# First-sweep transposes of a convolution trunk moved from TensorE to DMA

### What does this kernel compute?

```
h = concat([meta, x])                       # (4, 16+8192, 1024)
hn = rmsnorm(h, norm_g[0])                  # layer A: short convolution
bg, cg, xv, z = split(hn @ a_w_in)          # 1024 -> 4 x 2048
h = h + (silu(z) * bg * conv3(cg * xv)) @ a_w_out
hn = rmsnorm(h, norm_g[1])                  # layer B: Conformer convolution
ua, ub, z = split(hn @ b_w_in)              # 1024 -> 3 x 2048
v = silu(layernorm(conv31(ua * sigmoid(ub))))
h = h + (silu(z) * v) @ b_w_out
return rmsnorm(h, final_g)[:, 16:]
```

### Which lines change?

The eight transposes of a block and their eviction are gone, with the bank that they took in the rotation. In their place SyncE issues, for each block, eight transposing DMAs of 128 positions by 128 channels, from XN in SBUF to HN in SBUF. They stand ahead of the load of a later x block in SyncE's program. The tile's first projections wait for the DMAs' semaphores, one for each of the three XN buffers, and VectorE waits on the same semaphore before it writes an XN buffer again.

```diff
-ABANKS = a_banks()      # xv, cg, [tr], z, bg, [tr] of each unit
+ABANKS = [(kind, u) for u in range(NUA) for kind in ("xv", "cg", "z", "bg")]
...
-            def transposes(b):
-                e.wait_ge(s_xn, b + 1)
-                n = BLKS[b][1]
-                bank = trbank(bank_for("tr", b), n)
-                for kc in range(KC):
-                    ins = e.transpose(out=bank[:, kc, :], in_=XN[b % 3][0:n, kc * 128:(kc + 1) * 128], identity=IDB[0:n, 0:n])
-                ins.then_inc(s_tr, 1)
...
                 if u < 2 * NT and u % 2 == 0:
-                    e.wait_ge(s_hn, TILES[t][-1] + 1)
+                    for b in TILES[t]:
+                        e.wait_ge(d_hn[b % 3], 16 * KC * (b // 3 + 1))
                 proj_a(u, "xv", 0)
                 proj_a(u, "cg", 1)
-                if u < 2 * NT and 2 * u in SLOT_BLK:
-                    transposes(SLOT_BLK[2 * u])
                 proj_a(u, "z", 2)
                 proj_a(u, "bg", 3)
-                if u < 2 * NT and 2 * u + 1 in SLOT_BLK:
-                    transposes(SLOT_BLK[2 * u + 1])
...
-            def evac1(b):
-                o, n = BLKS[b]
-                e.wait_ge(s_tr, b + 1)
-                e.activation(out=HN[:, :, o:o + n], in_=trbank(a_bank("tr", b), n), func=AF.Copy).then_inc(s_hn, 1)
...
                 if b >= 3:
-                    e.wait_ge(s_tr, b - 2)
+                    e.wait_ge(d_hn[b % 3], 16 * KC * (b // 3))
...
+            def turn(b):
+                o, n = BLKS[b]
+                e.wait_ge(s_xn, b + 1)
+                for kc in range(KC):
+                    e.dma_start(out=HN[:, kc, o:o + n], in_=XN[b % 3][0:n, kc * 128:(kc + 1) * 128],
+                                transpose=True).then_inc(d_hn[b % 3], 16)
+
             def around(k):
-                if k + 1 in SLOT_BLK and SLOT_BLK[k + 1] + XNB < NBLK:
-                    load_x(SLOT_BLK[k + 1] + XNB)
+                if k + 1 in SLOT_BLK:
+                    turn(SLOT_BLK[k + 1])
+                    if SLOT_BLK[k + 1] + XNB < NBLK:
+                        load_x(SLOT_BLK[k + 1] + XNB)
```

More of the change, by code:

```diff
@@ L48 @@
         SLOT_BLK[4 * (_t - 1) + _i] = _b
[L51 to L60, removed]
-ABANKS = a_banks()
+ABANKS = [(kind, u) for u in range(NUA) for kind in ("xv", "cg", "z", "bg")]
 NAB = len(ABANKS)
@@ L226, in build_nc @@
         s_xn = sem("s_xn")
-        s_tr = sem("s_tr")
-        s_hn = sem("s_hn")
+        d_hn = [sem(f"d_hn{i}") for i in range(3)]
         s_pa = sem("s_pa")
@@ L272, in a_bank_done @@
             kind, n = ABANKS[i]
-            of = {"xv": s_xv, "cg": s_pc, "z": s_sz, "bg": s_v, "tr": s_hn}[kind]
+            of = {"xv": s_xv, "cg": s_pc, "z": s_sz, "bg": s_v}[kind]
             return of, n + 1
@@ L427, in pe_program @@
             e.wait_ge(s_cst, 1)
-            for k in range(-4, 0):
-                transposes(SLOT_BLK[k])
             for u in range(NUA):
@@ L478, in square1 @@
                 e.activation(out=JK1[0:n, :], in_=XS[b % XNB][0:n, :], func=AF.Square, accum_out=SSQ[0:n, b:b + 1]).then_inc(s_ssq, 1)
-            def evac1(b):
-                o, n = BLKS[b]
-                e.wait_ge(s_tr, b + 1)
-                e.activation(out=HN[:, :, o:o + n], in_=trbank(a_bank("tr", b), n), func=AF.Copy).then_inc(s_hn, 1)
             def around(k):
-                if k in SLOT_BLK:
-                    evac1(SLOT_BLK[k])
                 if k + 3 in SLOT_BLK:
@@ L929, in pool_program @@
                         if t == 3:
-                            e.wait_ge(s_tr, NBLK)
+                            for k in range(3):
+                                e.wait_ge(d_hn[k], 16 * KC * (NBLK // 3))
                         h = t - 3
```

### What did one profiled run look like?

The page is one execution under the profiler, slowest core; times in us unless marked ns, Lnnn a source line. Parts: engine busy times, 40 slices in busy tenths (PEclk is TensorE's granted clock), DMA queues, the critical chain, the costliest instruction groups (busy, mean ns, idle before and its releaser), DMA issues.

```text
span 2263.7 us, 35536 instructions; the slowest of 8 cores (2230.7 to 2263.7 us)
## 1 busy us (share of the span) xinstructions
PE 2173.9 (96%) x11328; PEld 1077.2 (48%) x11328; DVE 1338.4 (59%) x1919; ACT 695.1 (31%) x1147; POOL 349.1 (15%) x436
## 2 busy tenths in 40 slices
PE   5999999999999999999999799999999999999998
PEld 3454545454545454544444355555555544444443
DVE  5775666665656666523333365656666549777773
ACT  4641111111111111122222233333333455444441
POOL 3310000000000000000000123232323301221112
PEclk9999999999999999988899899999999999999999
DMA  8615320204242201386672455455444366565544
GB/s 204 173 49 95 76 56 20 56 22 74 45 70 48 47 20 50 100 204 180 176 208 68 85 134 124 122 138 121 122 120 120 108 201 179 150 189 167 170 128 149
DMA packets 154984, 258.53 MB, mean 114 GB/s; under 512 B 11728, under 2 KB 114288, under 8 KB 152112
## 3 DMA queue, kind: packets, MB, share of 16 engines
q1 hardware_dynamic: 137472, 184.93, 28.7%
q0 software_dynamic: 17328, 71.31, 15.6%
HBM read 192.99 MB, written 88.24 MB: 124 GB/s over the span
## 4 chain that ended last, share of the span: by engine, by line
PE 83%; DVE 5%; DMA 4%; issue 3%; SPq 2%; POOL 1%; ACT 1%; DVEq 0%; ACTq 0%; POOLq 0%
PE D L307 39%; PE D L356 17%; PE D L326 11%; PE D L394 6%; PE D L420 5%; PE D L374 3%; DMA UR<-U 2%; POOL RS L859 1%; DVE CVB L760 1%; SPq L1023 1%; SPq L1035 1%; DMA XS<-xin 1%; DVE CVB L765 1%; DVE OB L781 1%; PE D L339 1%
## 5 line engine op out<-in xcount | busy, mean ns | idle before, releaser
L307 PE MATMUL D<-HN,WA 128*128 128x512 bf16 (+2 forms) x4608 | 898.8, 357 | 8.4 <-ACT HN L483 5.5
L307 PEld LDWEIGHTS D<-HN,WA 128*128 128x128 bf16 x4608 | 449.7, 98 | 446.3 <-issue 11.6
L356 PE MATMUL D<-HN,WAB 128*128 128x512 bf16 (+3 forms) x2304 | 474.1, 361 | 0.4 <-DVE U L708 0.4
L356 PEld LDWEIGHTS D<-HN,WAB 128*128 128x128 bf16 x2304 | 209.9, 98 | 219.1 <-issue 3.9
L326 PE MATMUL D<-WOA,GT 128*128 128x512 bf16 (+1 forms) x1056 | 260.4, 410 | 0.0
L394 PE MATMUL D<-HN,WZ 128*128 128x512 bf16 x1024 | 227.6, 381 | 19.6 <-ACT SZB L549 16.1
L708 DVE SCALAR_TENSOR_TENSOR U<-SG,D 128x512 bf16<-128x512 f32 (+3 forms) x144 | 90.9, 631 | 228.8 <-PE D L356 208.3
L666 DVE SCALAR_TENSOR_TENSOR AA<-PC,PAR,AA 128x512 f32<-128x512 f32 (+2 forms) x288 | 200.4, 696 | 31.4 <-DVE AA L662 1.8
L657 DVE TENSOR_TENSOR PC<-D,XV 128x512 f32<-128x512 f32 (+2 forms) x144 | 91.6, 636 | 207.3 <-PE D L307 206.9
L907 POOL TENSOR_TENSOR ACC<-ACC,CVS 128x1024 f32<-128x1024 f32 x64 | 150.7, 2355 | 395.5 <-DVE CVS L731 395.5
L859 POOL TENSOR_TENSOR RS<-MS,CST 128x1 f32<-128x1 f32 (+1 forms) x98 | 105.2, 1073 | 662.6 <-DVE MS L628 662.6
(11 more groups left out here) (67 smaller groups left out, 1621.2 us busy)
## 6 DMA issues: line engine op xcount, KB each, us to landing
CVd<-CVS SPq DMA_DIRECT2D x64, 512.0 KB, 3.5
CVB<-CVd SPq DMA_DIRECT2D x128, 256.0 KB, 3.8
UR<-U SPq DMA_DIRECT2D x256, 64.5 KB
XS<-xin SPq DMA_DIRECT2D x32, 512.0 KB, 5.0
XR<-xin SPq DMA_DIRECT2D x32, 512.0 KB, 5.7
H2d<-H SPq DMA_DIRECT2D x32, 512.0 KB, 6.4
OB<-H2d POOLq DMA_DIRECT2D x32, 512.0 KB, 6.3
out<-OB POOLq DMA_DIRECT2D x32, 512.0 KB, 3.7
```

The lines of the kernel that those rows point to most:

```text
L307: ins = e.matmul(bank, lhsT=WA[j % 4][:, wi, kc, :], rhs=HN[:, kc, TOFF[t]:TOFF[t] + TLEN[t]], start=(kc == 0), stop=(kc == KC - 1))
L356: ins = e.matmul(bank, lhsT=WAB[j % 4][:, h, kc, :], rhs=b_view(j, t, HNP[:, kc]), start=(kc == 0), stop=(kc == KC - 1))
```

### How long did it take before?

| | before |
|---|---|
| time, median of 3 | 2245.79 us (2244.45 to 2489.55) |
| profiled execution's own time | 2265.31 us |
| its span, slowest core | 2263.7 us (cores 2230.7 to 2263.7) |
| TensorE matmul busy | 2173.9 us, 96% |
| VectorE, ScalarE busy | 1338.4 us (59%), 695.1 us (31%) |
| chain that ended last | PE 83%, DVE 5%, DMA 4%, issue 3%, SyncE queue 2% |
| HBM read, written | 192.99 MB, 88.24 MB |

### What happened to the run time?

The kernel now needs 10.2% more time.

The kernel after takes 2475.19 us (median) against 2245.12 us before, 1.102 times as long, with a 95% interval of 1.1004 to 1.1035: 230 us slower. The profiled execution's slowest core spans 2473.7 us.

The account below looks back on a forecast made before the run. TensorE waiting for HN in the first sweep was to bound the kernel, behind SyncE's issues (30 us late) or the DMA engines (90 us late). Taking 65 us of loss, it predicted 2310 us, range 2245 to 2450.

Parts of the forecast that it names:

- the place: The first of eight sweeps over the tokens, roughly the first 155 us; later sweeps find HN complete.
- the right wait, TensorE for HN: In the first sweep TensorE would wait for HN, taken as 65 us of loss.
- SyncE's issues: First sweep: 264 transposing DMAs at 0.57 us cost 150 us; with loads, stores and first block it ends 30 us late.
- The other term: First sweep: 33,024 packets at 76 ns take 156 us of all DMA engines; with 93 us of work, some 90 us late.
- loss of 65 us: First sweep: the net loss taken, with estimates of 30 us late by issue and 90 us late by DMA engines.
- 20 us to win: First sweep: 13 us of TensorE's transposes and perhaps 5 to 8 us of waits removed; about 2226 us if transposes are fast.
- a wait for landings at each tile: Before each tile the last block's landing stands where the eviction stood; 2245 us with this latency even if transposes are fast.

### Why was the prediction wrong?

The forecast was 2310 us, in a range of 2245 to 2450; measured were 2475.19 us. The direction and the place were right, the size was not.

- **Main cause.** The 264 transposing DMAs stand in a row in SyncE's queue, and each holds it for 1.23 us whatever it carries, with starts 1.27 us apart: 264 x 1.27 = 335 us, where TensorE needed about 150 us for the whole first sweep. The sweep's last tile, waiting for its part of the turned input HN, began at 385 us in place of 152 us; these 233 us make the 230 us of loss. With one DMA of 128 x 1024 in place of eight of 128 x 128 the hold stayed at 1.24 us, and the kernel took 2280.86 us. With halves, twice the instructions and the same bytes, it took 2795.04 us, 1.25 us for each added instruction. With the 256 DMAs behind the first block left plain, the turning left out, each took 0.62 us of the queue and the last tile began at 234 us. So 151 of the 233 us go with the transposing kind. Why a transposing DMA holds the queue twice as long as a plain one, no run shows.
- **The step that failed.** The prediction named the right wait, TensorE for HN, and SyncE's issues as one of two possible limits behind it, but priced a transposing issue by the one row of a plain DMA issue (0.57 us), and came to 150 us for the 264. The measured pitch is 2.2 times that. With 1.27 us the same sum, 14 us to the first block, 335 us, and 22 us of loads and stores, gives 371 us. Most of the 14 us from there to 385 us are a first block at 15.7 us, one wait of 7.7 us of SyncE for a normalised block in XN, and the 2.4 us in which the last DMA landed. No row of the kernel before had a transposing DMA, so nothing bore out 0.57 us as the price of one; the prediction took it all the same.
- **The other term was too large.** The prediction's second price took each of the 33,024 rows of 256 bytes for a packet at the queue's mean of 76 ns, 156 us of all DMA engines. The queue did gain 178944 - 137472 = 41472 packets, 33,024 and 32 for each of the 264 DMAs. But up to the start of the sweep's last tile, on core 6, before (to 152 us) and after (to 385 us), its row reads

```profile
q1 hardware_dynamic: 7104, 19.43, 41.4%
...
q1 hardware_dynamic: 48288, 27.73, 27.4%
```

so its packets took 0.414 x 152 = 63 us of all engines and then 0.274 x 385 = 105 us: some 43 us more, not 156. A mean over packets of 1.3 KB doesn't price short ones. The DMA engines were at 0.32 while SyncE issued, so they did not bind in this kernel. The prediction's loss of 65 us, between what the two prices gave (30 and 90 us), hid that only the queue mattered.
- **The gain was given back, as the prediction warned.** It had 20 us to win if transposes were cheap, or nothing with a wait for landings at each tile. With one plain copy a block in place of the transposing DMAs, the turning left out, the kernel stood at 1.002 times the one before (0.9963 to 1.0077), and the last tile of the first sweep began 14 us later on core 6. The 13 us of transposes did leave TensorE, but its first projections began at 38.21 us in place of 27.65, and a DMA's landing of 3.9 us in the median stood before each tile where a ScalarE eviction of 1.03 us had.
- **What the clock did.** In the kernel after, the stretches from 75 to 360 us had a mean granted clock of 0.61 to 0.67, between TensorE's two levels of 1.2 and 2.4 GHz; TensorE waited 17 to 33 us before each tile there. It cost little, since TensorE was waiting for SyncE. In the run with one plain copy a block the clock was 0.84 from 75 to 100 us, and the 64 matmuls of a tile took up to 16.8 us where they had taken 13.8.

The Trainium skill, page "DMA: Bandwidth & Descriptors", section "Rules for kernel authors", advises joining many small transfers into one large one, and says that under 64 KB one pays mostly overhead. The runs agree: a 32 KB transpose and a 256 KB one held the queue for 1.23 and 1.24 us in the median. At what size the overhead stops being most of the price, no run here shows.

### What carries over to other kernels?

Count the instructions that a change puts in one queue, and multiply by the hold of that kind of instruction; a price from another kind of DMA can be far off, here by a factor of 2.2. If the kind has no row in the trace, let the range allow for that. Work moved from a busy engine to DMA must land before its reader starts: compare its issue and landing, and not only its bytes, with the step that it replaces.

### What did the runs show that was not expected?

- A transposing DMA's hold on SyncE's queue does not depend on size from 64 x 128 to 128 x 1024 elements (1228, 1232 and 1238 ns in the median of three kernels). A plain one held it 0.60 us in the median at 128 x 128 and 0.61 us at 128 x 1024.
- Several chunks of 128 columns can be turned by one DMA into a three-dimensional destination.
- With one transpose for each block, one instruction that ran beside two weight loads held the queue for 17.2 to 35.5 us on the eight cores. On core 6 from 70 to 115 us the weight loads then took 33.2 us to land, where the run with plain copies took 15.5. From 75 to 100 us the DMA engines were busy throughout (a share of 1.17) and moved only 73 GB/s, against 232 GB/s with plain copies. So the 1.24 us held only where such loads were not in the way; why these transfers slow each other so much was not tried.
